# A hybrid decoder trunk on one core: the order of the weight-block splits and of the hidden-activation split inside the FFN jobs

### What does this kernel compute?

```python
def _swiglu(x, w_gu, w_down):
    a, b = jnp.split(x @ w_gu, 2, axis=-1)
    return (jax.nn.silu(a) * b) @ w_down

def _trunk(...):
    for i in range(DEPTH):
        x = x + 0.5 * _swiglu(_rmsnorm(x, norm_g[i, 0]), ffn_gu[i, 0], ffn_down[i, 0])
        ...
        x = x + m
        x = x + 0.5 * _swiglu(_rmsnorm(x, norm_g[i, 2]), ffn_gu[i, 1], ffn_down[i, 1])
```

### What does the change do?

In a G job that follows a G job, ACT now makes the high part of the hidden tile (h_high) right after the copy m1, before the copy u2, and the split of block group "4" is no longer done inside that job: both engines do it at the end of the job before (only the second job of an FFN keeps it inside). On DVE, in a D job that follows a G job, the split of group "2" of the next G job moves to the end of the D job, behind the low part of the hidden tile, where it stood behind XA and XB before. The instructions themselves, their shapes and their number stay.

```diff
@@ -215,11 +215,11 @@
         if before:
             out.append(f"silu.{j - 1}")
         if products:
-            out += [f"m1.{j}", f"u2.{j}"]
+            out.append(f"m1.{j}")
         if before:
             out.append(f"hh.{j - 1}")
         if products:
-            out.append(f"m5.{j}")
+            out += [f"u2.{j}", f"m5.{j}"]
     return " ".join(out)
@@ -1817,14 +1817,14 @@
                             silu(p)
                         copy(j, "m1", 1, 0)
                         if gate_before:
+                            h_high(p)
+                        if is_whole(p):
                             block_split(f, j, "4")
                         high("A")
                         copy(j, "u2", 6, 1)
-                        if gate_before:
-                            h_high(p)
                         high("x")
                         copy(j, "m5", 5, 3)
-                        high("12Lyz")
+                        high("12Lyz4")
                         continue
@@ -2308,7 +2308,6 @@
                     if is_gate(j):
                         if not gate_before:
-                            block_split(f, j, "2")
                             block_split(f, j, "L")
                             block_split(f, j, "4")
@@ -2324,14 +2323,14 @@
                         upper(j)
                         if gate_before:
                             h_low(p)
-                        if gate_before:
+                        if is_whole(p):
                             block_split(f, j, "4")
                         low("A1x")
                         lower_sum(j)
                         low("2y")
                         upper_second(j)
                         gate_scaled(j)
-                        low("Lz")
+                        low("L4z")
                         continue
@@ -2340,7 +2339,7 @@
                         low("1x")
                         first(p)
                         h_low(p)
-                        low("yz")
+                        low("2yz")
                         continue
```

### What did one profiled run look like?

One profiled execution on the slowest core, in us unless ns is written; L12 is line 12 of the kernel. 1 busy time (PEld: TensorE's weight loads), 2 busy tenths in 40 slices (PEclk: granted clock), 3 DMA queues, 4 the chain that ended last, 5 costly groups with the idle time before them and its releaser, 6 DMA issues.

```text
span 2565.2 us, 48562 instructions
## 1 busy us (share of the span) xinstructions
PE 2475.7 (97%) x19567; PEld 2385.0 (93%) x19567; DVE 1819.1 (71%) x2596; ACT 1096.9 (43%) x1810; POOL 786.5 (31%) x643
## 2 busy tenths in 40 slices
PE   6999999999999989999989999999999999899997
PEld 6999999898989889999989999989998998899997
DVE  7877776646464688777787777777557756877774
ACT  5444443424242454444554444543433345444443
POOL 3433321202020234333243333403530353433331
PEclk8999999999999999999989999999999999899999
DMA  4333333524242423333313333321122111233331
GB/s 117 89 104 103 101 99 128 188 88 177 99 177 83 156 66 89 104 104 102 100 58 109 104 100 105 107 78 53 50 69 87 36 50 54 59 107 101 103 104 59
DMA packets 295881, 247.96 MB, mean 97 GB/s; under 512 B 9940, under 2 KB 276364, under 8 KB 295664
## 3 DMA queue, kind: packets, MB, share of 16 engines
q1 hardware_dynamic: 281312, 197.32, 25.4%
q0 software_dynamic: 14352, 47.58, 5.3%
HBM read 218.81 MB, written 26.05 MB: 95 GB/s over the span
## 4 chain that ended last, share of the span: by engine, by line
PE 89%; DVE 6%; ACT 3%; issue 1%; POOL 0%; DMA 0%; ACTq 0%; SPq 0%; POOLq 0%; DVEq 0%
PE ps L1586 31%; PE ps L1607 19%; PE ps L1218 19%; PE ps L1402 5%; PE ps L1025 3%; PE ps L1113 1%; DVE wl L2193 1%; PE ps L1136 1%; PE ps L1122 1%; PE ps L1642 1%; DVE parts L2181 1%; PE ps L1346 1%; PE ps L1412 1%; PE ps L1068 1%; PE ps L1383 1%
## 5 line engine op out<-in xcount | busy, mean ns | idle before, releaser
L1586 PE MATMUL ps<-xch,wh 128*128 128x260 f32 x2352 | 672.2, 286 | 31.4 <-ACT kept L1778 27.5
L1586 PE MATMUL ps<-xch,wl 128*128 128x260 f32 x2352 | 670.5, 285 | 0.0
L1586 PE MATMUL ps<-xcl,wh 128*128 128x260 f32 x2352 | 669.3, 285 | 0.0
L1586 PEld LDWEIGHTS ps<-xch,wh 128*128 128x128 f32 x2352 | 449.4, 191 | 35.1 <-ACT kept L1778 31.3
L1586 PEld LDWEIGHTS ps<-xcl,wh 128*128 128x128 f32 x2352 | 448.6, 191 | 0.0
L1586 PEld LDWEIGHTS ps<-xch,wl 128*128 128x128 f32 x2352 | 448.0, 190 | 0.0
L2193 DVE TENSOR_TENSOR wl<-raw,wh 128x1024 fp32r<-128x1024 f32 (+1 forms) x204 | 271.1, 1347 | 19.1 <-ACT wh L1748 18.9
L1218 PE MATMUL ps<-xh,wh 128*128 128x260 f32 x1280 | 270.9, 293 | 1.5 <-DVE rot L2416 0.8
L1218 PE MATMUL ps<-xh,wl 128*128 128x260 f32 x1280 | 261.5, 286 | 0.0
L1218 PE MATMUL ps<-xl,wh 128*128 128x260 f32 x1280 | 261.4, 286 | 0.0
L1607 PE MATMUL ps<-hh,more_h 128*128 128x260 f32 x1152 | 231.7, 282 | 0.6 <-DVE x L2281 0.6
(11 more groups left out here) (429 smaller groups left out, 5136.3 us busy)
## 6 DMA issues: line engine op xcount, KB each, us to landing
raw<-in_ffn_gu_dram SPq DMA_DIRECT2D x128, 512.0 KB, 5.0
raw_third<-in_ffn_gu_dram SPq DMA_DIRECT2D x48, 512.0 KB, 4.8
raw<-in_ret_w_in_dram SPq DMA_DIRECT2D x48, 512.0 KB, 4.4
raw<-in_ffn_down_dram SPq DMA_DIRECT2D x80, 256.0 KB, 2.9
s_ring<-in_state_ret_dram POOLq DMA_DIRECT2D x32, 512.0 KB, 6.5
out_dram<-s_ring POOLq DMA_DIRECT2D x32, 512.0 KB, 3.5
raw<-in_gdn_w_in_dram SPq DMA_DIRECT2D x32, 512.0 KB, 5.0
raw_third<-in_ffn_down_dram SPq DMA_DIRECT2D x48, 256.0 KB, 2.9
```

The source lines that it names most:

```text
L1586: m_ = nc.tensor.matmul(o, w_, r_, start=m in (1, 2, 5) and t == 0 and n == 0, stop=t == KP - 1 and n == 2, skip_group_check=m in (3, 4, 6 ...
```

### How fast was the old version?

| | |
|---|---|
| time, median of 3 runs (lowest to highest) | 2566.78 us (2566.2 to 2571.2) |
| profiled execution: its time, its span | 2566.78 us, 2565.2 us |
| PE busy | 2475.7 us, 97% |
| DVE busy | 1819.1 us, 71% |
| ACT busy | 1096.9 us, 43% |
| POOL busy | 786.5 us, 31% |
| mean granted TensorE clock | 0.978 of full |
| chain that ended last | PE 89%, DVE 6%, ACT 3%, issue 1% |
| of it the gate and up products, line 1586; the down products, line 1607 | 31%; 19% |

### Did it help?

The edit cost 3.2% of the run time.

| | before | after |
|---|---|---|
| time, median (lowest to highest) | 2566.49 us (2561.64 to 2571.2), 4 runs | 2651.72 us (2638.92 to 2656.33), 4 runs |
| ratio after / before, 95% interval | | 1.0324 [1.0283, 1.0366] |
| profiled execution, span | 2565.2 us | 2643.1 us |
| PE busy | 2475.7 us, 97% | 2487.6 us, 94% |
| chain that ended last | PE 89%, DVE 6% | PE 67%, DVE 24% |

The change makes the kernel 3.2% slower, 85 us between the medians. The interval of the ratio puts the time at 2639 to 2660 us for 2566.5 before; the forecast was 2632 us with a range of 2585 to 2650, and the median lies 1.7 us above it. The number of instructions is the same, 48562, and PE's busy time grew by only 12 us, so the time is in waits.

A forecast was written before the change was run, and what follows sets the result against it. The prediction took PE to set the pace where the change acts, with slack on DVE and ACT. Its terms: 2566.8 + 70 (stalls) - 3 (G runs) = 2633.8, taken as 2632 us, range 2585 to 2650.

The forecast's parts named there:

- PE becomes bound by XB: After each D job, PE's product 2 waits for XB, until now 0.7 us early, because group 2's split stands ahead.
- The two engines take turns: DVE's split behind hl sits out POOL's 1.76 us sum to 133.6, ends at 134.2, and XB ends at 135.6.
- The stall of 1.1 us: PE stands 1.1 us at product 2 after a D job, 64 times over four FFNs: about +70 us.
- The runs of G jobs give 3 us back: In runs of G jobs, earlier h_high and moved group 4 shorten a chain through DVE: 3 us back.
- The way to the other side: DVE splits before POOL's waiting sum, XB costs PE nothing, G runs give 5 us: 2562 us; no separate chance given.

### Why was the prediction right in direction and in its main mechanism, and where its terms were off?

The main cause: in a D job (a job of the down products) DVE's low part of weight-block group 2 was put between the low part of the hidden tile, hl, and the two adds of finished output tiles into x, XA and XB, and there it met a block sum on POOL. It took 1.78 us instead of the 0.68 us that it takes undisturbed, and XB came late. PE, which may start product 2 of the G job that follows (a job of the gate and up products) only after XB, stood for 1.2 us in 60 of the 64 places where a G job follows a D job. With that one line put back the kernel took 2567.34 us, 0.3% above before; with that one line moved and nothing else it took 2636.28 us, 2.8% above before. The full change took 2651.72 us, 3.2% above.

**PE becomes bound by XB (right).** The prediction said that XA and XB had 0.7 us to spare and that the split in front of them would use more. The trace of the changed kernel shows 61 waits of PE for the add into x, none of which existed before, and the period of a D and a G job went from 15.83 to 17.06 us. The forecast counted 64 stalls; 60 were full ones, for in four places POOL's sum came late, and the split took 0.68 us.

**The two engines take turns (right, and shown).** The prediction had to choose: DVE runs its split straight behind hl, in 0.68 us, or POOL's sum, already waiting, goes first. In the changed kernel the sum was issued at 135.93, waited for hl to end at 136.53, and ran to 137.68; the split, issued at 136.45, ended at 138.23. With group 2 alone moved and POOL's sum held back until the split was done, the split took 0.68 us in 60 of 64 places, the period was 15.93 us, and the kernel took 2573.49 us instead of 2636.28 us. So the place of the split alone costs 0.1 us a period, and the meeting with POOL costs 1.1 us. The Trainium skill, page "SBUF — State Buffer", section "Who interferes with whom", says that a DVE instruction with two SBUF inputs contends with a GpSimd (here POOL) instruction that reads SBUF. It calls the ports that the two share an exclusive lock. The traces agree, with 1.78 us against 0.68 us for the split. By the same section a DVE instruction with at most one SBUF input, outside the 2-port modes, does not contend; here the adds XA and XB, one of whose inputs is in PSUM, took 1.29 us for the pair beside a running sum.

**The stall of 1.1 us (right mechanism, a little small, and near by luck).** The period grew by 1.22 us. The rows of PE in the changed kernel show it: from the last matmul of product 1 to the first of product 2 1.26 us pass (138.29 to 139.55) where 0.12 us is the usual spacing, and the next matmul follows after 0.20 us instead of 0.12 us. That makes 1.14 + 0.08 = 1.22 us. The forecast took its 1.1 us as the end of XB, 135.6, less the start of product 2, 134.5, and both were late. For product 2 it started from 133.06, the end of the D job's last matmul, whereas product 1 began at 132.90 (PE before):

```profile
132.90 0.28 PE L1586 MATMUL ps<-xch,wh 128*128 128x260 f32 x1
...
134.34 0.28 PE L1586 MATMUL ps<-xch,wh 128*128 128x260 f32 x1
```

So product 2 could have started at 134.34. XB ended 3.80 us after the start of hl, which in the times of the trace before is 131.56 + 3.80 = 135.36 and not 135.6; the two adds took 1.29 us and not the 1.43 us that they took before. What the forecast left out is that PE starts 0.11 us after XB and is another 0.08 us late at its second matmul: 135.36 - 134.34 + 0.11 + 0.08 = 1.21 us. These errors nearly cancel, and the count of 64 was too high by 4, so that the forecast 70 us came near the measured 60 x 1.22 = 73 us is partly luck.

**The runs of G jobs give 3 us back (wrong, in sign).** The step said that making the high part of the hidden tile earlier, and splitting group 4 at the end of the job before, would shorten a chain through DVE. Instead the hidden tile came later. Here is the changed kernel in such a run (timelines of DVE, POOL, ACT and PE):

```profile
75.21 1.22 DVE L2193 TENSOR_TENSOR wl<-raw,wh 128x1024 fp32r<-128x1024 f32 x1
76.35 1.79 DVE L2193 TENSOR_TENSOR wl<-mixed,wh 128x512 fp32r<-128x512 f32 x1
78.06 0.69 DVE L2251 TENSOR_TENSOR gated<-ps,rinv 128x520 f32<-128x520 f32 x1
...
75.26 2.33 POOL L799 TENSOR_TENSOR raw<-raw 128x512 f32<-128x512 f32 x1
...
79.65 0.64 ACT L1792 ACTIVATE hh<-hx 128x520 fp32r<-128x520 f32 x1 [3.43 <-DVE hx L2261]
80.19 1.04 ACT L1748 ACTIVATE wh<-raw 128x1024 fp32r<-128x1024 f32 x1
81.14 0.65 ACT L1778 ACTIVATE kept<-ps 128x260 f32<-128x260 f32 x2
...
81.56 0.39 PE L1586 MATMUL ps<-xch,wh 128*128 128x260 f32 x1 [1.70 <-ACT kept L1778]
```

The split of group 4 (76.35) now meets a POOL sum too and takes 1.79 us in front of the scaling sr (line 2251), where before it took 0.68 us later in the job. So the hidden tile is late; ACT stands 3.43 us in front of its high part (line 1792), and u2, a copy out of PSUM that PE waits for and that is now behind it in ACT's list, is late: PE stands 1.70 us for it, where before it did not wait for this copy. From the FFN's reciprocal to its first XA group 4 moved alone cost 1.1 us in each FFN, h_high moved alone nothing (0.1 us less), and both together, with group 2 in its old place, 1.9 us (57.9 to 59.8 us). Nothing of that came back later in the FFN: with these two moves the four FFNs took 1410.4 us against 1402.7 us. So about 8 us were lost where 3 us were forecast as gained; the kernel with these two moves took 1.0033 [1.0012, 1.0054] of the time before. That the two cost more together than the sum of each alone is measured; that it comes by way of the late u2 is read from the rows above, and no run tests it by itself.

Together: 73 us from the stalls and 8 us from the runs of G jobs are 81 us, and in the profiled executions the four FFNs took 1402.7 us before and 1483.9 us after, 81.2 us more. The medians lie 85 us apart, with an interval of 73 to 94 us. The forecast of 2632 us was 20 us under the median, which lies 1.7 us above its range of 2585 to 2650 us. Of these 20 us, 11 are the runs of G jobs with their wrong sign, 3 the stalls, and 2 the rounding of 2633.8 down to 2632; the remaining 4 are within the spread of single runs.

**The way to the other side (fell).** That DVE goes on with the split ahead of a waiting POOL sum, so that XB costs PE nothing, would have left the D and G jobs at 15.8 us; they took 17.06 us in the changed kernel, with the split at 1.78 us. What it said of the time was nearly right for the case that the split does go first: with POOL held the period was 15.93 us.

### What carries over to other kernels?

Look on the timeline for what POOL does at the moment at which a DVE instruction with two SBUF inputs is to be put: behind a waiting POOL sum it took here not 0.68 but 1.78 us. Work without a reader in the next microseconds goes behind the instruction that frees a PSUM bank, not in front of it, even where the engine is only 70% busy; here the place alone cost 0.1 us a time, and 1.2 us when a POOL sum came between. And a copy that waits for another engine should not stand in front of one that PE waits for; here that cost nothing until the other engine was late.

### What did the runs show of the hardware that was not expected?

In the stretches read here DVE and POOL hand over in turn: an instruction that waits goes before the next one of the engine that has just finished, as the POOL sum issued at 135.93 goes before the split issued at 136.45, when DVE's instruction in front of both ends at 136.53. So a string of DVE instructions does not keep POOL out, and one of them can pay for a whole POOL sum. What decides is which of the two comes first. In the changed kernel the split paid in 60 places; in the four where POOL's sum waited for a weight block and came 0.04 to 0.5 us behind the split, the split took 0.68 us, and the sum was the one that took longer. The closest of them (DVE, then POOL):

```profile
1577.02 0.68 DVE L2193 TENSOR_TENSOR wl<-raw_third,wh 128x512 fp32r<-128x512 f32 x1
...
1577.06 1.81 POOL L797 TENSOR_TENSOR mixed<-raw 128x512 f32<-128x512 f32 x1 [0.51 <-DMA raw<-in_ffn_gu_dram]
```

A PE wait costs more than its idle time in the profile: 0.97 us of idle made the period 1.22 us longer, since a matmul is drawn 0.28 us long at a spacing of 0.12 us, and the second one behind the wait follows after 0.20 us.

Runs of the same changed kernel lay 17 us apart (2638.92 to 2656.33 us), and in order of their mean granted clock: 0.983 of full speed in the fastest, 0.976 in the slowest. The difference, 0.007 of 2650 us, is 18.5 us, about the whole spread. It is larger than the whole loss in the runs of G jobs. By the seven profiled executions, one of each kernel, the spread lies mostly outside the FFNs: the rest of the kernel, the same in all of them, took 1151 to 1166 us, while the periods of a D and a G job repeat to a few hundredths of a us from run to run. That is why the loss in the G jobs was read from the trace.
